# Two transposes issued ahead of two token-tile loads in the first merge of a hybrid decoder layer

## The diff under test

In chunks 2, 3, 5 and 6 of the first merge, SyncE issued for each of two tiles first the load of the tile four further on (where there is one), then the transpose. Now it issues both transposes, waits until the second has landed, and then issues both loads.

```diff
@@ -1480,14 +1480,16 @@
         turn_probabilities(0, 7)
         for j in range(8):
             if j in (2, 3, 5, 6):
-                for n in range(2):
-                    i = {2: 0, 3: 2, 5: 4, 6: 6}[j] + n
-                    if i + 4 < NT:
-                        load_b(i + 4)
+                first = {2: 0, 3: 2, 5: 4, 6: 6}[j]
+                for i in (first, first + 1):
                     sp.wait_ge(*at("b normed", i))
                     if i >= 1:
                         sp.wait_ge(*at("h", 1, i - 1))
                     transpose(("h", 1, i), HB[:, :, i * P:(i + 1) * P])
+                if first < 4:
+                    sp.wait_ge(*at("h", 1, first + 1))
+                    for i in (first + 4, first + 5):
+                        load_b(i)
             if j == 6:
                 sp.wait_ge(*at("b normed", 7))
                 engine.dma_start(out=gBs[0][:, :], in_=gains_d[2]).then_inc(*dma("gain0_loaded", ("third gain",)))
```

## What the kernel has to compute

```
h = rms_norm(x, norm_mix)
b_a, c_a, u_a, u_p, q_x, g_a, g_p, g_x = split(h @ w_in)      # 1024 -> 8192
y_a = (b_a * causal_depthwise_conv(c_a * u_a, conv_w)) @ w_conv_out
y_p = einsum(multiscale_causal_pool(u_p), w_pool) * pool_scale
y_x = memory_cross_attention(q_x, rms_norm(mem, norm_mem), w_kv) @ w_xattn_out
x = x + (sigmoid(g_a) * y_a + sigmoid(g_p) * y_p + sigmoid(g_x) * y_x) @ w_out
h = rms_norm(x, norm_ffn)
x = x + (silu(h @ w_gate) * (h @ w_up)) @ w_down
return rms_norm(x, norm_final)
```

## The kernel as it stood

| | |
|---|---|
| time, median of 3 runs | 1134.28 us (1133.84 to 1161.94) |
| the profiled execution, its own time | 1132.28 us |
| its span (slowest core, 5) | 1130.7 us |
| spans of cores 0 to 7 | 1127.8, 1119.6, 1129.8, 1117.6, 1119.3, 1130.7, 1128.4, 1119.2 us |
| busy: TensorE, VectorE, ScalarE | 97%, 61%, 31% of the span |
| TensorE busy from 260 to 280 us, cores 0 to 7 | 13.68, 20.00, 13.50, 20.00, 19.89, 13.02, 13.39, 20.00 us |
| granted clock from 260 to 280 and 280 to 300 us, core 5 | 0.89 and 0.86 |
| the same, core 3 | 1.00 and 1.00 |

### Its profile

One profiled execution on the slowest core, in us unless ns is written; L12 is line 12 of the kernel. 1 busy time (PEld: TensorE's weight loads), 2 busy tenths in 40 slices (PEclk: granted clock), 3 DMA queues, 4 the chain that ended last, 5 costly groups with the idle time before them and its releaser, 6 DMA issues.

```text
span 1130.7 us, 15160 instructions; the slowest of 8 cores (1117.6 to 1130.7 us)
## 1 busy us (share of the span) xinstructions
PE 1093.1 (97%) x5398; PEld 522.4 (46%) x5398; DVE 694.1 (61%) x830; ACT 345.5 (31%) x616; POOL 79.1 (7%) x153
## 2 busy tenths in 40 slices
PE   7999999997999999999999999999999999999998
PEld 3666555453544444444444444444444434444444
DVE  5544464562765655654357586698856478998323
ACT  5434334323212223331221132133334133333211
POOL 2100100100011010001001010210000000000000
PEclk9999999998999999999999999999999999999999
DMA  9999892688488989365025268499859435410232
GB/s 247 172 198 164 122 212 66 94 144 136 75 140 212 254 172 173 66 138 112 1 56 112 38 113 222 133 167 173 162 142 268 130 75 85 84 19 1 84 109 106
DMA packets 78921, 146.38 MB, mean 129 GB/s; under 512 B 46571, under 2 KB 46571, under 8 KB 78592
## 3 DMA queue, kind: packets, MB, share of 16 engines
q0 software_dynamic: 21456, 77.64, 40.7%
q1 hardware_dynamic: 57392, 67.78, 22.4%
HBM read 185.27 MB, written 23.07 MB: 184 GB/s over the span
## 4 chain that ended last, share of the span: by engine, by line
PE 86%; DVE 6%; DMA 4%; issue 3%; ACT 1%; DVEq 0%; SPq 0%; ACTq 0%
PE ps L357 65%; PE ps L499 20%; DVE tmp L944 4%; DMA arena<-hb 3%; DMA arena<-x 1%; DVE tmp L1015 1%; ACT tmp L645 1%; PE ps L370 0%; DVEq L78 0%; ACT tmp L703 0%; DVE hb L947 0%; DVE smx L1045 0%; ACT hA L645 0%; DVE arena L944 0%; DVE tmp L1139 0%
## 5 line engine op out<-in xcount | busy, mean ns | idle before, releaser
L944 DVE TENSOR_TENSOR tmp<-ps,tmp 128x512 f32<-128x512 f32 (+3 forms) x242 | 223.6, 924 | 212.8 <-PE ps L357 179.4
L357 PE MATMUL ps<-arena,ring 128*128 128x512 bf16 (+1 forms) x1600 | 333.3, 368 | 7.8 <-ACT tmp L645 7.8
L645 ACT ACTIVATE tmp<-ps 128x512 f32<-128x512 f32 (+4 forms) x224 | 165.5, 758 | 475.0 <-PE ps L357 243.5
L357 PEld LDWEIGHTS ps<-arena,ring 128*128 128x128 bf16 x1600 | 157.0, 98 | 179.7 <-issue 11.9
L357 PE MATMUL ps<-hA,ring 128*128 128x512 bf16 (+4 forms) x1088 | 202.5, 344 | 3.0 <-ACT hA L645 2.5
L357 PE MATMUL ps<-arena 128*128 128x512 bf16 (+1 forms) x854 | 181.3, 374 | 0.0
L357 PEld LDWEIGHTS ps<-hA,ring 128*128 128x128 bf16 x1088 | 106.0, 98 | 93.4 <-issue 5.9
L357 PEld LDWEIGHTS ps<-arena 128*128 128x128 bf16 x854 | 83.6, 98 | 96.3
L499 PE MATMUL ps<-hA,ring 128*128 128x512 bf16 x352 | 90.5, 379 | 13.2 <-DVE tmp L944 10.9
L944 DVE TENSOR_TENSOR tmp<-tmp 128x1024 f32<-128x1024 f32 (+7 forms) x64 | 70.2, 1097 | 41.1 <-ACT tmp L645 36.1
L499 PE MATMUL ps<-ring 128*128 128x512 bf16 x352 | 90.9, 381 | 0.0
(11 more groups left out here) (88 smaller groups left out, 683.8 us busy)
## 6 DMA issues: line engine op xcount, KB each, us to landing
ring<-w_in POOLq DMA_DIRECT2D x48, 512.0 KB, 12.8
ring<-w_gate_up POOLq DMA_DIRECT2D x44, 512.0 KB, 6.1
arena<-x SPq DMA_DIRECT2D x32, 512.0 KB, 6.6
tmp<-x_scr SPq DMA_DIRECT2D x24, 512.0 KB, 4.6
x_scr<-arena SPq DMA_DIRECT2D x16, 512.0 KB, 4.3
out<-tmp SPq DMA_DIRECT2D x15, 512.0 KB, 3.0
arena<-w_down POOLq DMA_DIRECT2D x11, 512.0 KB, 28.7
ring<-w_kv POOLq DMA_DIRECT2D x8, 512.0 KB, 17.4
```

The source lines that it names most:

```text
L357: ins = engine.matmul(o, l, r, start=s0, stop=s1)
L645: return engine.activation(out=out, in_=in_, func=func, **kw)
L944: return engine.tensor_tensor(out=out, in0=in0, in1=in1, op=op)
```

## Expected

TensorE was taken as the bound, with one 7.6 us gap in chunk 4 of the first merge. A load wait of 6 to 11 us would replace it, summing to -2 to +3 us: 1133 us, range 1120 to 1144.

## On the chip

The edit saved 1.1% of the run time.

| | before | after |
|---|---|---|
| time, median | 1134.56 us | 1122.76 us |
| ratio, after to before | | 0.9893, 95% interval 0.9871 to 0.9916 |
| span of the slowest core in the profiled execution | 1130.7 us | 1122.1 us |
| spans of cores 0 to 7, after | | 1117.2, 1119.5, 1118.3, 1120.1, 1118.8, 1117.2, 1118.3, 1122.1 us |

A forecast was written before the change was run, and what follows sets the result against it.

The forecast's parts named there:

- The bound: TensorE binds without a gap, except 7.6 us waiting for ScalarE in chunk 4, first merge, on cores 0, 2, 5, 6.
- The transposes: First merge, core 5: without token loads each transpose takes 2 to 4 us less; transpose 3 lands near 270 us.
- The token loads: Issued behind transpose 3, they take 5 to 10 us; tile 7's square waits for its load until 275 to 280.
- The sum: Chunk 4, first merge: a gap of 6 to 11 us in place of 7.6, making -2 to +3 us.
- the case named for the faster side: Transposes shrink to 5 us each and TensorE's gap in chunk 4 closes: about 1121 us.
- The slower side: Late token loads meet the weight loads and land near 287 us; the gap becomes 18 us, the time 1146 us.

## Looking back

### Why the prediction was right about the place and wrong about the sum

The main cause: before, on four of eight cores, the fourth DMA transpose of the first merge (transpose 3) went out 1.4 to 2.8 us behind the first of five weight loads of another queue and took 16.7 to 18.8 us. ScalarE waited for it 12.2 to 13.4 us and TensorE 6.3 to 7.6 us. It left that late because transpose 2, which must land first, had token loads ahead of it and behind it and took 12.2 to 13.7 us there. With both transposes ahead of the token loads, transpose 2 takes 3.1 to 7.1 us and transpose 3 has landed 1.4 to 4.1 us before the weight loads are issued, on every core. The gap is gone, and the kernel went from 1134.56 to 1122.76 us. With plain copies in place of the transposes and the copy in question moved behind the weight loads, all eight cores showed the gap and the kernel took 1134.26 us; with four of those weight loads held until that copy had landed, it took 1122.69 us. Two limits: that pair shows it for copies, and for transposes the evidence is the eight cores before against after. And with copies in the order before, the copy in transpose 2's place took 7.5 to 9.6 us and the kernel 1122.84 us, without a gap: the loss also needed a transpose 2 that on four cores was slower than a copy, and why it was is open.

Point by point:

- **The bound: right.** The prediction said that TensorE runs without a gap except in chunk 4 of the first merge, on cores 0, 2, 5 and 6, where it waits 7.6 us on core 5, and that a lower clock makes up the rest of their 9 to 13 us. On core 5 this place gave back 11.26 us: 7.55 and 0.85 us of waits and 2.54 us of matmuls at a lowered clock.
- **The transposes: wrong, and this is the step that failed.** The prediction took "2 to 4 us less for each transpose" for the removal of two token loads, and had transpose 3 land near 270 us. Transpose 2 went from 13.7 to 3.3 us and transpose 3 from 17.6 to 4.9 us, and it landed at 251.7 us. The median of 13.9 us for a transpose was read as a price of the transpose, to be reduced by its share of the token loads. It was the price of what else was in flight, and a transpose alone took 3.1 us. The rows that said so were there: the four transposes of core 5 behind that median took 14.1, 3.2, 13.7 and 17.6 us, and on core 3 of the same profile transpose 3 went out 1.95 us ahead of the weight loads and took 3.1 us. The prediction weighed of such cores only that their transposes land in time.
- **The token loads: wrong for the same reason.** The prediction gave them 5 to 10 us behind transpose 3, "with the weight loads nearly done". The weight loads had not begun: on core 5 the first token load left at 251.7 us, 3.5 us ahead of the first weight load, and the second had landed by about 256.5 us. The latest landing that keeps TensorE busy, 269.2 us before, is near 268 us after, as the chunk starts 1.1 us earlier.
- **The sum: wrong.** It was -2 to +3 us, as a new wait for the load was to replace the wait for the transpose, and made 1133 us. No such wait exists, and the kernel took 11.8 us less than before. What came about, within 2 us, is the case named for the faster side: 1121 us with the transposes at 5 us each and the gap closed. The measured time lies within the stated range of 1120 to 1144 us only because the range reached down to that case; as far as the sum goes, that is luck.
- **The slower side (late loads meeting the weight loads, 1146 us)** did not happen. Its own gap of 18 us in place of 7.6 makes about 1145 us, which the range left out as well. What it feared is real. It is the mechanism of the kernel before: a tile that went out behind those loads landed 15 to 19 us later.

Why transpose 3 left late on some cores only: transpose 2, with a token load ahead of it, one behind it and a weight load beside it, took 6.7 to 9.0 us on four cores and 12.2 to 13.7 us on the other four, and the weight loads left between the two outcomes. Which cores lose is not fixed. In 12 executions of the kernel before, two to six of the eight cores lie between 1125.8 and 1134.6 us and the others below 1122.0 us, and not always the same cores. As the slowest core sets the time, every one of the 12 paid.

The Trainium skill, "DMA: Bandwidth & Descriptors", section "Issuing engines are not separate DMA queues", says that DMAs of all issuing engines run on the same 16 DMA engines and interleave. The traces agree: a tile on SyncE's queue took 17.9 us behind weight loads on GpSimd's, with no other load on its own queue, and 4.6 us with four of them held back.

What stays open: whether it matters that the loads wait for the landing of the second transpose, rather than only follow it in the queue, and whether the new order in chunk 3 alone would have done, as the change moves the loads of tiles 4 and 5 in chunk 2 too. Neither was tried. Also open is why transpose 2 had two speeds before.

### What to carry to other kernels

A median time to landing is not the price of a transfer: set each one against what the other queues issued in the microseconds before it, on a core where it was quick and on one where it was slow. A small transfer that an engine waits for should leave ahead of a burst of prefetches, or the burst should wait for it; here the prefetches could wait some 7 us at no cost. Where only some cores lose, look for a race that is decided by one or two microseconds, since the slowest core collects every loss.

### What the runs showed of the hardware

A 256 KB tile landed in 2.9 us as a copy and 3.1 us as a transpose when no other DMA of its core was under way (the second tile, number 1, in the new order, on all eight cores), and in 15 to 19 us when it left 1 to 3 us behind the first of five weight loads of 512 KB on another queue.

Mixed with token loads and one weight load, transposes lost more than copies did on four of the eight cores. Stretches of core 5 before, while transpose 2 was under way (the last two columns are the DMA share and GB/s):

```profile
248.00:250.00 2.00, 2.00 (x11) 0.92 (x10) 1.89 (x2) 1.02 (x1) 0.00 (x0) 1.00 1.36 61
250.00:252.00 2.00, 2.00 (x11) 0.88 (x9) 1.72 (x4) 0.00 (x0) 0.00 (x0) 1.00 1.01 30
252.00:254.00 2.00, 2.00 (x11) 0.90 (x10) 1.48 (x2) 1.03 (x1) 0.00 (x0) 1.00 1.25 58
```

and of core 5 in the kernel with plain copies in place of the transposes, in the order before:

```profile
250.00:252.00 2.00, 2.00 (x11) 0.93 (x10) 1.78 (x4) 1.02 (x1) 0.00 (x0) 1.00 1.04 158
252.00:254.00 2.00, 2.00 (x11) 0.93 (x10) 1.72 (x2) 0.49 (x1) 0.00 (x0) 1.00 1.01 206
```

The DMA engines show as fully busy in both, but move 30 to 61 GB/s in one and 158 to 206 in the other. On core 3 before, where transpose 2 took 8.9 us, they moved 163 and 133 GB/s from 248 to 250 and from 250 to 252 us. The Trainium skill, "Advanced Engine Details and Errata", section "X-Bar Transpose (TRN2)", has transpose DMAs as fast as regular ones. The runs agree for a lone tile (3.1 against 2.9 us) and do not for this mixture on four of eight cores (12.2 to 13.7 against 7.5 to 9.6 us). What makes those four differ was not found.
